# Preparing the gated chunks one further ahead, and re-placing the steps of the merged loop

**Profile.** One profiled execution on the slowest core, in us unless ns is written; L12 is line 12 of the kernel. 1 busy time (PEld: TensorE's weight loads), 2 busy tenths in 40 slices (PEclk: granted clock), 3 DMA queues, 4 the chain that ended last, 5 costly groups with the idle time before them and its releaser, 6 DMA issues. The chain is left out here.

```text
span 3547.5 us, 60867 instructions
## 1 busy us (share of the span) xinstructions
PE 3288.2 (93%) x24524; PEld 2972.8 (84%) x24524; DVE 1240.2 (35%) x2528; ACT 689.7 (19%) x1424; POOL 999.8 (28%) x650
## 2 busy tenths in 40 slices
PE   7999798888999689999999999998989999999998
PEld 7998465565666489999999999996659999999998
DVE  6711656555556325000013225113653400003123
ACT  1000344444444213000000102002230300001011
POOL 3543111111111052333322333221336222233232
PEclk9999689899979689999999999997769999999999
DMA  4121433334332650111111112111112111111112
GB/s 134 47 47 34 124 95 103 106 95 111 88 96 79 223 184 25 42 47 47 47 44 49 42 39 90 48 47 33 47 56 93 36 48 45 44 43 47 50 42 77
DMA packets 327716, 247.96 MB, mean 70 GB/s; under 512 B 28488, under 2 KB 322257, under 8 KB 325764
## 3 DMA queue, kind: packets, MB, share of 16 engines
q1 hardware_dynamic: 326140, 234.34, 22.6%
q10 hardware_dynamic: 720, 8.55, 0.6%
q0 software_dynamic: 640, 2.10, 0.2%
HBM read 220.36 MB, written 45.63 MB: 75 GB/s over the span
## 5 line engine op out<-in xcount | busy, mean ns | idle before, releaser
L573 PE MATMUL ps<-X_rounded,c_w_hi 128*128 128x344 f32 x2712 | 874.1, 322 | 8.5 <-DVE c_xla L934 7.9
L575 PE MATMUL ps<-X_rounded,c_w_rounded 128*128 128x344 f32 x2712 | 869.8, 321 | 0.0
L574 PE MATMUL ps<-c_xla,c_w_hi 128*128 128x344 f32 x2112 | 675.3, 320 | 0.0
L518 POOL CAST c_w_hi<-c_w 128x1024 fp32r<-128x1024 f32 (+1 forms) x145 | 165.1, 1139 | 1263.4 <-DMA c_w<-in_w_ffn_gate 694.2
L573 PEld LDWEIGHTS ps<-X_rounded,c_w_hi 128*128 128x128 f32 x2712 | 510.9, 188 | 10.9 <-issue 9.0
L575 PEld LDWEIGHTS ps<-X_rounded,c_w_rounded 128*128 128x128 f32 x2712 | 510.5, 188 | 0.0
L574 PEld LDWEIGHTS ps<-c_xla,c_w_hi 128*128 128x128 f32 x2112 | 398.8, 189 | 0.6
L520 POOL TENSOR_TENSOR c_w_rounded<-c_w,c_w_hi 128x1024 fp32r<-128x1024 f32 (+1 forms) x145 | 387.1, 2669 | 11.6
L573 PE MATMUL ps<-c_f_hi,c_w_hi 128*128 128x344 f32 x1056 | 341.5, 323 | 14.4 <-DVE c_f_lo L1000 14.4
L575 PE MATMUL ps<-c_f_hi,c_w_rounded 128*128 128x344 f32 x1056 | 339.4, 321 | 0.0
L574 PE MATMUL ps<-c_f_lo,c_w_hi 128*128 128x344 f32 x1056 | 337.8, 320 | 0.0
(11 more groups left out here) (526 smaller groups left out, 5301.3 us busy)
## 6 DMA issues: line engine op xcount, KB each, us to landing
X<-in_cache_nsa_kv SPq DMA_DIRECT2D x256, 192.0 KB
c_w<-in_w_ffn_gate SPq DMA_DIRECT2D x44, 512.0 KB, 3.9
c_w<-in_w_ffn_up SPq DMA_DIRECT2D x44, 512.0 KB, 3.8
c_w<-in_w_ffn_down SPq DMA_DIRECT2D x32, 704.0 KB, 4.7
v_packed<-in_cache_nsa_kv SPq DMA_DIRECT2D x256, 64.0 KB, 2.5
in_even_w<-in_w_in_even SPq DMA_DIRECT2D x52, 256.0 KB, 3.2
c_w<-in_w_in_odd SPq DMA_DIRECT2D x50, 256.0 KB, 3.3
x_spilled<-H ACTq DMA_DIRECT2D x2, 4128.0 KB, 13.3
```

Source lines behind the costliest of these rows:

```text
L518: pool.tensor_copy(whi, wraw).then_inc(w_split, 1)
L573: pe.matmul(dst, whi, xhi, start=first, stop=False)
L574: pe.matmul(dst, whi, xlo, start=False, stop=False)
L575: return pe.matmul(dst, wlo, xhi, start=False, stop=last)
```

**Timings so far.**

| what | before |
|---|---|
| time, median of 3 runs (lowest, highest) | 3543.57 us (3543.55, 3545.11) |
| profiled execution: its own time | 3549.24 us |
| its span | 3547.5 us |
| TensorE matmul busy | 3288.2 us (93%) |
| VectorE / GpSimd / ScalarE busy | 1240.2 / 999.8 / 689.7 us |
| TensorE's granted clock, mean of the span | 0.934 of full speed |
| granted clock in the two slices of the gated stage, in tenths | 7, 6 |

**Computes.**

```python
def gla_chunked(q, k, v, log_a, S0):            # layer 1's mixer, chunk by chunk
    b = jnp.cumsum(la, axis=3)
    qt, kt = q * jnp.exp(b), k * jnp.exp(-b)
    att = jnp.where(causal, einsum('bhncd,bhnsd->bhncs', qt, kt), 0.0)
    intra = einsum('bhncs,bhnse->bhnce', att, v)
    kdec = k * jnp.exp(b[..., -1:, :] - b)
    def step(S, xs):
        o = einsum('bhcd,bhde->bhce', qt_c, S) + in_c
        S = S * gl_c[..., None] + einsum('bhcd,bhce->bhde', kd_c, v_c)
        return S, o

def reference(...):
    for layer in range(DEPTH):                  # 2
        # even: delta rule + sparse attention;  odd: odd_mixer -> rms_norm(gla(...)) * silu(r)
        xp = layer_norm(ALPHA * xp + yp, ...);  xs = layer_norm(ALPHA * xs + ys, ...)
        xp = layer_norm(ALPHA * xp + swiglu(xp, ...), ...);  xs = ... # same weights
    return xp, xs, caches and states            # nsa_win_s is the old window moved by one row
```

**Change tried.** In the gated stage the loop prepares chunk c+2 while chunk c runs, in another order on each engine; the sum of squares goes to bank 1 instead of 6; the copy of the chunk ends moves from VectorE to ScalarE; four scans become one. The outer products leave TensorE: the eight value rows are written to DRAM and read back spread over 128 partitions, and ScalarE scales them by the keys. In the merged loop places 2 and 4 stay free instead of 3, steps from 4 on come one place later, VectorE and ScalarE take several steps at other points of a unit, ScalarE's copies of step 2 come in two halves, and GpSimd starts on the small blocks of step 3 before the full product is ready. The window state is copied in the first chain's FFN.

```diff
@@ chain_phase, SyncE
             for n in range(2, KF):
                 fetch_up(n)
+                if odd and n >= 4 and n % 2 == 0 and (n - 4) // 2 < NS:
+                    b = (n - 4) // 2
+                    sp.dma_start(r.o_win_s[0]...[b, 0:511, :], r.state_nsa_win[0]...[b, 1:512, :]).then_inc(shifted, 16)
...
+            if odd:
+                sp.wait_ge(shifted, 16 * NS)
@@ even_core_phase
-            return slot if slot < 3 else slot - 1 if slot > 3 else 99
+            return {0: 0, 1: 1, 3: 2, 5: 3}.get(slot, slot - 2 if slot > 5 else 99)
...
-                pool.wait_ge(at_ready, c + 1)
+                pool.wait_ge(a32_ready, c + 1)
                 masked(c, 0)
...
-                for lv in range(2, LEVELS):
+                for lv in range(2, SMALL_LEVELS):
+                    masked(c, lv)
+                pool.wait_ge(at_ready, c + 1)
+                for lv in range(SMALL_LEVELS, LEVELS):
                     masked(c, lv)
@@ even_core_phase, VectorE, one unit
-                        head = [step(3 * u)] + [step(3 * u + 1)] * (1 - u % 2)
+                        if u % 2 == 0:
+                            delta(c, step(3 * u))
                         max_win(i, j)
-                        for k in head:
-                            if k not in LATE:
-                                delta(c, k)
+                        if u > 1:
+                            delta(c, step(3 * u + 1 - u % 2))
                         weigh_win(i, j)
-                        for k in head:
-                            if k in LATE:
-                                delta(c, k)
+                        if u == 1:
+                            delta(c, 2)
                         pages_kept(c, u)
                         max_sel(i, j + 1)
                         if u % 2:
                             delta(c, step(3 * u + 1))
+                        elif u < 6:
+                            delta(c, step(3 * u + 2))
                         weigh_sel(i, j + 1)
                         if j % 2:
                             fetch_after(i, j)
-                        delta(c, step(3 * u + 2))
+                        if u == 0:
+                            delta(c, 1)
+                        elif u % 2 or u == 6:
+                            delta(c, step(3 * u + 2))
@@ gla_phase, SyncE
+            sp.wait_ge(tok_kept, 1)
+            sp.dma_start(r.v_rows, VROW).then_inc(rows_out, 16)
+            sp.wait_ge(rows_out, 16)
+            load_row(0)
+            load_row(1)
@@ gla_phase, ScalarE
-            def chosen(s):
...
+            def outers(s):
+                act.wait_ge(vb_in[s % 2], 16 * (s // 2 + 1))
+                for h in H4:
+                    mm = act.activation(VB[s % 2][:, h, :], VB[s % 2][:, h, :], ACT.Copy,
+                                        scale=r.H[:, OK + h, T + s:T + s + 1])
+                mm.then_inc(vb_scaled, 1)
@@ gla_phase, TensorE, the chunk loop
                 state(c)
+                turn_values(c + 1)
                 outputs(c)
-                turn_values(c + 1)
                 if c:
                     matvecs(c - 1)
                 scores(c + 1)
                 turn_keys(c + 1)
-                outers(c, 0)
                 sums(c)
-                outers(c, 1)
@@ gla_phase, VectorE, the chunk loop
-                queries(c + 1)
+                if c + 3 < TT:
+                    scan(c + 3)
+                moves(c)
                 state(c)
-                versions(c + 1)
-                if c + 2 < TT:
-                    scan(c + 2)
                 mask(c + 1)
-                moves(c, 0)
+                if c + 2 < TT:
+                    queries(c + 2)
                 output(c)
-                moves(c, 1)
+                if c + 2 < TT:
+                    versions(c + 2)
```

More of the change, by code:

```diff
@@ L500, in _ @@
                 fetch_up(n)
+                if odd and n >= 4 and n % 2 == 0 and (n - 4) // 2 < NS:
+                    b = (n - 4) // 2
+                    sp.dma_start(r.o_win_s[0].rearrange("b w c g d -> b w (c g d)")[b, 0:511, :],
+                                 r.state_nsa_win[0].rearrange("b w c g d -> b w (c g d)")[b, 1:512, :]
+                                 ).then_inc(shifted, 16)
             for n in range(2 * KD):
                 fetch_down(n)
+            if odd:
+                sp.wait_ge(shifted, 16 * NS)
             for n in range(n_odd):
@@ L1437, in even_core_phase @@
         shifted = nc.alloc_semaphore("es_shifted")
-        cleared, ordered = [nc.alloc_semaphore("ed_" + s) for s in ("cleared", "ordered")]
+        cleared, ordered, a32_ready = [nc.alloc_semaphore("ed_" + s) for s in ("cleared", "ordered", "a32_ready")]
         kp_in = [nc.alloc_semaphore(f"es_kp_in{u}") for u in range(2)]
@@ L1528, in _ @@
             sp.wait_ge(sc_stored, 32 * (TT * NS // 2) + 16)
-            sp.wait_ge(shifted, 16 + 16 * NS)
+            sp.wait_ge(shifted, 16)
             for u in range(2):
@@ L1720, in delta @@
                     pe.wait_ge(am_ready, c * LEVELS + 1)
+                    pe.wait_ge(at_ready, c + 1)
                     each32(6, AM32[:, 0], ident32).then_inc(p_ready, 1)
@@ L1859, in begin, with values_scaled, keys_scaled @@
                 act.activation(SQ[:], r.H[:, Q_A:Q_A + 8, bass.ds(c * P, P)], ACT.Square).then_inc(squared, 1)
+            def values_scaled(c):
+                act.wait_ge(decay_ready, c + 1)
+                act.wait_ge(kv_turned, c + 1)
+                for h in H4:
+                    act.activation(VB[:, h, :], bank(6)[:, h, :], ACT.Copy, scale=tk[:, h:h + 1])
+            def keys_scaled(c):
+                act.wait_ge(kbg_ready, c + 1)
+                for h in H4:
+                    mm = act.activation(KE[:, h, :], bank(7)[:, h, :], ACT.Copy, scale=e4[:, 4 + h:5 + h])
+                mm.then_inc(kdv_ready, 1)
             def delta(c, k):
@@ L1916, in _ @@
                         exp_win(i, j)
-                        if u % 2:
-                            delta(c, step(3 * u))
+                        if u > 1:
+                            delta(c, step(3 * u + 1 - u % 2))
                         keep_sel(i, j, 1)
+                        if u == 1:
+                            values_scaled(c)
                         if u % 2:
@@ L1922, in _ @@
                         keep_win(i, j, 0)
-                        if u % 2 == 0:
-                            delta(c, step(3 * u + 1))
+                        if u == 1:
+                            keys_scaled(c)
                         exp_sel(i, j + 1)
+                        keep_win(i, j, 1)
                         if u:
                             delta(c, step(3 * u + 2))
-                        keep_win(i, j, 1)
                         pages_kept(c, u)
                         if u == 0:
-                            delta(c, step(3 * u + 2))
+                            delta(c, 1)
         @block.vector
@@ L2168, in gla_phase @@
     az = [x[:, 2048 + 1024 * u:2048 + 1024 * u + 2 * CW].rearrange("p (m n) -> p m n", m=2) for u in range(2)]
-    VM, VROW = x[32:32 + NS, 4096:5120], x[32:32 + NS, 5120:6144]
+    VB = [x[:, 4096 + 1024 * u:5120 + 1024 * u].rearrange("p (h e) -> p h e", h=4) for u in range(2)]
+    VROW = x[32:32 + NS, 5120:6144]
     QNf = x[:, 6144:7168]
-    g2, ktok, OQ_ = x[0:16, 7168:7680], x[0:32 + NS, 7168:7680], x[:, 7680:7680 + GV]
+    g2, OQ_ = x[0:16, 7168:7680], x[:, 7680:7680 + GV]
     QN = QNf.rearrange("p (h s c) -> p h s c", h=4, s=NS)
@@ L2189, in gla_phase @@
                  "kt_kept", "ds_ready", "o_ready", "o_squared", "sq_summed", "o_summed", "o_logged", "ro_ready",
-                 "o_scaled", "gated", "stored", "qn_filled", "dec_ready", "tok_turned", "tok_kept", "vm_ready",
-                 "outer", "moved", "matvec", "moved_out", "oq_kept", "oq_turned", "os_squared", "os_summed",
+                 "o_scaled", "gated", "stored", "qn_filled", "dec_ready", "tok_turned", "tok_kept", "rows_out",
+                 "vb_scaled", "eb_ready", "moved", "matvec", "moved_out", "oq_kept", "oq_turned", "os_squared", "os_summed",
                  "os_logged", "ros_ready", "os_scaled", "v_zero")
@@ L2197, in gla_phase @@
          kt_kept, ds_ready, o_ready, o_squared, sq_summed, o_summed, o_logged, ro_ready,
-         o_scaled, gated, stored, qn_filled, dec_ready, tok_turned, tok_kept, vm_ready,
-         outer, moved, matvec, moved_out, oq_kept, oq_turned, os_squared, os_summed,
+         o_scaled, gated, stored, qn_filled, dec_ready, tok_turned, tok_kept, rows_out,
+         vb_scaled, eb_ready, moved, matvec, moved_out, oq_kept, oq_turned, os_squared, os_summed,
          os_logged, ros_ready, os_scaled, v_zero) = [nc.alloc_semaphore("gl_" + n) for n in names]
+        vb_in = [nc.alloc_semaphore(f"gl_vb_in{u}") for u in range(2)]
         s_in = [nc.alloc_semaphore(f"gl_s_in{u}") for u in range(4)]
@@ L2251, in load, with load_row @@
```

(94 more changed lines are left out.)

42 lines of the change are left out of this document (12 added, 30 removed).

**Estimate beforehand.** TensorE was taken to set the pace in both changed stages. From 3543.6 us, 35 us for the gated stage and 14 us for the merged loop were subtracted, giving 3495 us, range 3466 to 3521 us.

**After the run.**

| | before | after |
|---|---|---|
| time, median (lowest, highest), 4 runs each | 3544.34 us (3543.55, 3546.96) | 3454.43 us (3450.96, 3455.46) |
| profiled execution: its own time / its span | 3549.24 / 3547.5 us | 3455.46 / 3453.7 us |

The account below looks back on a forecast made before the run.

Parts of the forecast that it names:

- the small blocks: Merged loop: TensorE's small blocks wait behind GpSimd's masks, 9.0 us, one of three waits the change aims at.
- the work and the waits of the gated stage: Gated stage: 46.3 us of TensorE work and waiting removed over eight chunks, about 11 us given back, leaving 35 us.
- waits for the versions: Gated stage: TensorE's scores stand still 14.1 us in all until VectorE's last version is there; making versions earlier removes this.
- gave 11 us back: Gated stage: about 11 us lost to the longer start, the last chunk and a sums, norm, output chain showing between chunks.
- VectorE stayed under TensorE: Gated stage: losing 10.6 us of end copies, VectorE should stay under TensorE's shorter chunk of about 16 us.
- "more": Gated stage: gain above 35 us if a denser TensorE keeps its higher clock; no size given.
- Only its waits can be won: Merged loop: TensorE is busy in most of every slice, so only waits can be won; 14 us counted of 36.2.
- the window turns: Merged loop: TensorE's window turns wait behind VectorE's weighting, which stood behind delta steps, 16.7 us.
- the wait for the score copy: Merged loop: page means wait behind the score copy, 10.5 us, three waits of up to 5.3 us.
- the guess that the copies of the state made the score copy late: Merged loop: page means' 10.5 us of waiting probably came from stores queued behind the state copies.
- no cost in the first chain: First chain's FFN: the moved state copies cost nothing, as weights are fetched ahead of a busy TensorE.

**Why the prediction was wrong.**

**The main cause, outright.** The change is 90 us faster because TensorE does less, waits less and runs its remaining matmuls at a higher clock; the forecast of 49 us was for the first two, in sum about right, and left the third out. In the two profiled executions the same matmuls (records of the trace) took 21.4 us less in the gated loop (118.3 to 96.9 us over 1106 records, at a granted clock of 0.72 and 0.92) and 20.4 us less in the merged loop (679.2 to 658.8 us over 7584 records, at 0.88 and 0.91). Together that is 41.8 us, and the forecast of 3495 us missed 3454 by 41; that the two agree so closely is luck, as the part of the merged loop is uncertain by some 7 us (below). For the gated loop the cause is shown by a run of its own, for the merged loop the split is less sure.

**Right in size: the work and the waits of the gated stage.** The forecast took 46.3 us of outer products and of waits for the versions out of the loop and gave 11 us back. The loop lost 32.2 us of outer products and a net 5.4 us of TensorE's idle time (21.6 to 16.1 us, 7.5 us of it a new wait for the normed output), 37.6 us against the 35 counted. The 32.2 us are themselves a price at the lower clock: with the chunks prepared ahead the same 64 records took 23.9 us. The start of the stage up to its first state product grew from 42 to 44 us, and VectorE stayed under TensorE as was said, but only just: 96.1 us busy to TensorE's 96.9.

**The step that failed: treating a matmul's time as fixed.** The sum took rows of the kernel before as what remains after the cut, and a higher clock stood there as "more", without a number. The trace of the kernel before held it: a state product averaged 606 ns over the stage at a mean clock of 0.72, and there were two levels under that mean. In seven of eight chunks the eight records of a state product took 3.4 to 3.8 us, in the remaining one 1.99 us; after the change six of eight took 1.97 to 1.99 us, near the ratio of the clock's two levels, 1.2 and 2.4 GHz. The Trainium skill, "TensorE: Matmul & The Clock Gate", section "A second HAM failure mode: psum-queue depth-cycling", tells of a kernel in which short idle times of TensorE between groups of matmuls make the clock swing between these levels. This trace agrees that it swings within one loop, with 1.99 us and up to 3.78 us for the same eight records; but idle time alone does not order the runs here, as the table shows, with a clock of 0.82 at 9.1 us of it and 0.92 at 16.1 us.

The following table holds the 1106 records that all versions of the gated loop share, without outer products and without added matmuls, with the clock of the loop:

| gated loop | granted clock | same 1106 records | idle TensorE |
|---|---|---|---|
| before | 0.72 | 118.3 us | 21.6 us |
| outer products moved to ScalarE alone | 0.79 | 113.6 us | 33.4 us |
| chunks prepared ahead alone, outer products kept | 0.82 | 105.0 us | 9.1 us |
| before, with 28.2 us of useless matmuls in its waits | 0.83 | 102.2 us | 12.7 us |
| the whole change | 0.92 | 96.9 us | 16.1 us |

That the clock is a cause and no mere companion is shown by the useless matmuls: added to the kernel before, they made TensorE 28.2 us busier, everything else on it took 23.4 us less, and the stage took 211.0 us instead of 213.2. Unchanged, the stage took 213.2, 214.3 and 217.0 us in three profiled executions, with a clock of 0.72, 0.73 and 0.72 in its loop, so the rise to 0.83 is not chance.

**Which part gave what.** With the chunks prepared ahead alone the kernel was 32 us faster, more than twice the 14.1 us of waiting that the forecast had for it, and 21.6 us of that came from the same 1170 matmuls running faster. With the outer products moved alone it was 23 us faster, less than their 32.2 us: the wait for the versions grew to 18.1 us and 6.1 us of waiting for the norm came up. So the two terms of the sum were missed in opposite directions, and 32 + 23 = 55 us together come near the 58.2 us of the whole stage.

**The merged loop.** "Only its waits can be won" was the wrong sentence: the same matmuls took less time there too. The waits came out as forecast in size, 15.6 us of idle time against 14, but that was luck, for they did not go where it was said. The forecast named three waits: the window turns waited 20.1 us for VectorE after and 19.7 before, the small blocks 15.9 us for VectorE after and 9.0 for GpSimd before, and only the wait for the score copy, 10.5 us, went off the list; the three together won 3 us. The larger part came from a wait that was not named, TensorE's for ScalarE's copies of the turned blocks, 25.8 us before and 15.2 after. With the copies of the window state moved alone the kernel was 10 us faster, and the wait for the score copy stayed at 9.1 us; with the steps re-placed alone it was 18 us faster, and that wait was gone though the copies still ran in the loop. So the guess that the copies of the state made the score copy late was wrong.

**What stays open.** How much of the merged loop's gain is clock is not settled. Its unchanged code took 785.1, 775.5, 784.1 and 770.7 us in four profiled executions, at clocks of 0.88, 0.91, 0.88 and 0.89 and with 661 to 679 us of TensorE's busy time and 87 to 99 us of idle time. So the 20.4 us may hold some of this spread: against the mean of the four (672.3 us) the busy time fell by 13.5 us, and the idle time by 16.5. The 748.9 us after and the 755.8 us with the steps alone lie below all four. Useless matmuls in the waits of this loop were not tried. Why the copies cost 10 us is open too: with them moved TensorE was idle for 89.3 us, within the range of the four. And which part of TensorE's feed sets the level of the clock in the gated loop is not shown. With the outer products gone and the waits left, three of eight state products were at the fast level; with the waits gone and the outer products left, two of eight; with both gone, six of eight.

**Right: no cost in the first chain.** The state copies among the FFN's weights cost nothing that shows: from the merged loop's end to the gated stage it took 1273.3 us after and 1274.9 us before.

**What to carry to other kernels.**

Where the granted clock of a stage is well below 1, read the time of one and the same matmul in its fast and its slow stretches before adding up a gain: work and waits that leave TensorE may take the slow level with them, and in the gated loop that term, 21.4 us, was as large as all of TensorE's idle time before, 21.6 us. A cheap test is to put useless matmuls into the waits: if the stage gets no longer although TensorE does more, the clock has paid for them. And when two parts of a change are in series on one engine, price each with the other still in place: moving work off TensorE alone uncovered the wait behind it, and removing the wait alone gave more than the wait (32 us for 14.1).

**What the runs showed that was not expected.**

The busier loop had the lower clock. With the chunks prepared ahead and the outer products kept, TensorE was busy 128.9 us of 138, and the granted clock was 0.82, with chunks at the low level in between; with the outer products gone too it was busy 96.9 us of 113, and the clock was 0.92.

VectorE paid for GpSimd being near. The middle one of the three version products, with the same shape, took 560 ns before and 2275 ns after in the loops. Groups of VectorE before and after:

```profile
L2622 DVE TENSOR_TENSOR gl_kv<-gl_kv,gl_t 128x256 f32<-128x256 f32 x7 | 3.9, 560 | 0.2
```

```profile
L2641 DVE TENSOR_TENSOR gl_kv<-gl_kv,gl_t 128x256 f32<-128x256 f32 x7 | 15.9, 2275 | 0.2
```

In six chunks of the timeline after it starts during GpSimd's product for the output gate, takes 2.46 or 2.47 us and ends 0.3 us behind it. VectorE's row of one of them, then GpSimd's:

```profile
2489.16 2.46 DVE L2641 TENSOR_TENSOR gl_kv<-gl_kv,gl_t 128x256 f32<-128x256 f32 x1
```

```profile
2488.73 2.60 POOL L2343 TENSOR_TENSOR H<-gl_os,H 128x1024 f32<-128x1024 f32 x1 [0.20 <-DVE gl_os L2665]
```

The Trainium skill, "SBUF — State Buffer", section "SBUF: two separate sides", says that VectorE with two SBUF inputs and a GpSimd operation that reads SBUF share one pair of ports, which the one that starts first holds for a whole instruction while the other is blocked; the trace agrees, with 2.46 us here beside a mean of 0.56 us before. What it cost the chunk was not tried; TensorE's largest listed wait for VectorE in this loop is the 7.5 us in all for the normed output.
